# Gate and up projections of the FFN as a seven-product block scheme in float32

### Which function is being tuned?

```python
mix = (m_a * y_a + m_b * y_b) @ w_out
x = x + ga1 * rmsnorm(mix, g_post_mix)
h = rmsnorm(x, g_pre_ffn) * (1 + sc2) + sh2
f = (jax.nn.silu(h @ w_ff_gate) * (h @ w_ff_up)) @ w_ff_down
x = x + ga2 * rmsnorm(f, g_post_ffn)
```

### Which lines change?

The up stage takes gate over up as a 2 x 2 block matrix (rows: gate and up columns of one unit; columns: the lower and the upper four of the 8 feature tiles), and the tokens as the other one (two halves of 528). Instead of eight block products it forms seven, and sums of blocks before and after them. Each product is 2 x 4 matmuls of 264 columns into a pair of PSUM banks; the four pairs are used in turn. VectorE forms three token sums once, and GpSimd a fourth; for each unit GpSimd forms four weight sums of 128 x 512 and one product of 128 x 528, ScalarE one copy and two sigmoids, and VectorE seven additions with an operand in PSUM and three products in SBUF, all of 128 x 528. Two sets of ring slots alternate between units. The room for the sums is found by writing `x2T` to DRAM at the start of the stage, one tile at a time, and reading it back in the down stage; the last eight hidden units go where `x2T` lay. The slots of the down weights are reordered, and the mix stage loads ahead the weights of one unit in place of two.

```diff
     m.x2T = m.zT[:, 0:KD, :]
-    m.guT = m.big[:, KD * T:(KD + KF) * T].rearrange("p (u t) -> p u t", t=T)
+    m.products = m.big[:, KD * T:2 * KD * T]
+    m.x2late = m.products.rearrange("p (u t) -> p u t", t=T)
+    m.fore = m.big[:, 2 * KD * T:(KD + KF) * T].rearrange("p (u t) -> p u t", t=T)
+    m.aft = m.big[:, 0:KD * T].rearrange("p (u t) -> p u t", t=T)
+    m.x2_kept = nc.dram_tensor("x2_kept", (P, KD, T), F32, kind="Internal").ap()
...
-            for hh in range(2):
-                for c, w in enumerate(("w_ff_gate", "w_ff_up")):
-                    sp.dma_start(m.ring[:, 2 + 2 * hh + c], w_block(I[w][0], hh * P)).then_inc(m.w_in[2 + 2 * hh + c], 16)
+            for c, w in enumerate(("w_ff_gate", "w_ff_up")):
+                sp.dma_start(m.ring[:, 4 + c], w_block(I[w][0], 0)).then_inc(m.w_in[4 + c], 16)
...
+HALF = T // 2
+NH = HALF // 2
+FORE = KF - KD
...
+class Quarters:
+
+
+    def __init__(self, m, raw, sums):
+        a, b = m.ring[:, raw[0]], m.ring[:, raw[1]]
+        self.slots = raw
+        self.a11, self.a12, self.a21, self.a22 = a[:, 0:4, :], a[:, 4:8, :], b[:, 0:4, :], b[:, 4:8, :]
+        self.s1, self.s2, self.s4 = sums
+        self.s3 = self.a21
+
+
 def stage_ffn_up(m, I, O):
 
     nc, ps = m.nc, m.ps
...
+    l0 = m.loads
+    quarter = lambda a: a.rearrange("p (k n) -> p k n", n=P)
+    sets = [Quarters(m, (4, 5), (m.ring[:, 3, 0:4, :], quarter(m.acc[:, 0:512]), m.ring[:, 3, 4:8, :])),
+            Quarters(m, (0, 1), (m.ring[:, 2, 0:4, :], m.ring[:, 2, 4:8, :], quarter(m.acc[:, 512:1024])))]
...
+    b11, b12 = m.hT[:, 0:4, 0:HALF], m.hT[:, 0:4, HALF:T]
+    b21, b22 = m.hT[:, 4:8, 0:HALF], m.hT[:, 4:8, HALF:T]
+    W4 = 4 * HALF
+    t1, t2, t4 = [m.products[:, W4 * i:W4 * (i + 1)].rearrange("p (k t) -> p k t", t=HALF) for i in range(3)]
+    t3 = b12
+    spare = [m.products[:, 3 * W4 + HALF * i:3 * W4 + HALF * (i + 1)] for i in range(4)]
+    spare += [m.rest[:, HALF * i:HALF * (i + 1)] for i in range(5)]
+    two = lambda a: a.rearrange("p (n t) -> p n t", t=NH)
+    p, a, s11 = [[two(spare[2 * i + hh]) for hh in range(2)] for i in range(3)]
+    c11, c22, s12 = [two(x) for x in spare[6:9]]
+    wide = lambda b: ps[:, 2 * b:2 * b + 2, 0:NH]
+    SLOT = (0, 1, 2, 3, 0, 1, 2), (3, 0, 1, 2, 3, 0, 1)
...
+    phases = [(0, FORE // 2, m.fore), (FORE, KD // 2, m.aft)]
+
+    def one(pe, rows, cols, b):
+        for n in range(2):
+            ins = product(pe, ps[:, 2 * b + n, 0:NH], rows, lambda k: cols[:, k, n * NH:(n + 1) * NH])
+        ins.then_inc(made, 1)
...
-            with sp.Fori(1, IT) as it:
+            for c, w in enumerate(("w_ff_gate", "w_ff_up")):
+                sp.dma_start(m.ring[:, c], w_block(I[w][0], P)).then_inc(m.w_in[c], 16)
+            for k in range(KD):
+                sp.dma_start(m.x2_kept[:, k], m.x2T[:, k]).then_inc(kept, 16)
+            with sp.Fori(1, KF // 2) as it:
                 for hh in range(2):
+                    sp.wait_ge(made, it * 14 + (7 * hh - 7))
                     for c, w in enumerate(("w_ff_gate", "w_ff_up")):
-                        slot = 2 + 2 * hh + c
-                        sp.wait_ge(m.w_used, it * 4 + (u0 + 2 * hh + c - 3))
+                        slot = sets[hh].slots[c]
                         sp.dma_start(m.ring[:, slot], dyn_block(I[w][0], it * 2 + hh)).then_inc(m.w_in[slot], 16)
             for u in range(2):
+                sp.wait_ge(made, 7 * (KF - 1 + u))
                 for c in range(3):
-                    slot = 3 * u + c
-                    if slot >= 2:
-                        sp.wait_ge(m.w_used, u0 + 2 * KF - 4 + slot - 2 + 1)
-                    load_down(sp, m, I, u, c, slot)
+                    load_down(sp, m, I, u, c)
 
...
-            with pe.Fori(0, IT) as it:
...
+            for u0, n_it, _ in phases:
+                with pe.Fori(0, n_it) as it:
+                    for hh in range(2):
+                        q, u, b = sets[hh], u0 + hh, SLOT[hh]
+
+                        pe.wait_ge(m.w_in[q.slots[0]], it * 16 + 16 * (l0[q.slots[0]] + u0 // 2 + 1))
+                        pe.wait_ge(joined, it * 20 + (10 * u + (6, 5)[hh]))
+                        one(pe, q.a11, b11, b[0])
+
+                        pe.wait_ge(joined, it * 20 + (10 * u + (9, 5)[hh]))
+                        one(pe, q.a12, b21, b[1])
+
+                        pe.wait_ge(left, it * 8 + (4 * u + 2))
+                        pe.wait_ge(right, 2)
+                        pe.wait_ge(joined, it * 20 + (10 * u + (9, 6)[hh]))
+                        one(pe, q.s2, t2, b[2])
+
+                        pe.wait_ge(joined, it * 20 + (10 * u + 9))
+                        one(pe, q.s1, t1, b[3])
+
+                        pe.wait_ge(left, it * 8 + (4 * u + 3))
+                        pe.wait_ge(right3, 1)
+                        pe.wait_ge(copied, it * 6 + (3 * u + 1))
+                        one(pe, q.s3, t3, b[4])
+
+                        pe.wait_ge(left, it * 8 + (4 * u + 4))
+                        pe.wait_ge(joined, it * 20 + (10 * u + 11))
+                        one(pe, q.s4, b22, b[5])
+
+                        pe.wait_ge(m.w_in[q.slots[1]], it * 16 + 16 * (l0[q.slots[1]] + u0 // 2 + 1))
+                        pe.wait_ge(right, 3)
+                        pe.wait_ge(joined, it * 20 + (10 * u + 12))
+                        one(pe, q.a22, t4, b[6])
...
+            for u0, n_it, _ in phases:
+                with act.Fori(0, n_it) as it:
+                    for hh in range(2):
+                        u = u0 + hh
+
+                        act.wait_ge(made, it * 14 + (7 * u + 1))
+                        act.activation(p[hh], wide(SLOT[hh][0]), ACT.Copy).then_inc(copied, 1)
+                        act.wait_ge(joined, it * 20 + (10 * u + 11))
+                        act.activation(s11[hh], c11, ACT.Sigmoid).then_inc(copied, 1)
+                        act.wait_ge(joined, it * 20 + (10 * u + 16))
+                        act.activation(s12, a[hh], ACT.Sigmoid).then_inc(copied, 1)
...
-            dve.sem_inc(bank, 3)
...
+            dve.sem_inc(joined, 10)
+            dve.tensor_tensor(t1, b12, b11, ALU.subtract).then_inc(right, 1)
+            dve.wait_ge(right, 1)
+            dve.tensor_tensor(t2, b22, t1, ALU.subtract).then_inc(right, 1)
+            dve.wait_ge(right, 2)
+            dve.tensor_tensor(t4, b21, t2, ALU.subtract).then_inc(right, 1)
+            for u0, n_it, to in phases:
+                if u0:
+                    dve.wait_ge(kept, 16 * KD)
+                with dve.Fori(0, n_it) as it:
+                    for hh in range(2):
...
+                        def joined_ge(j):
+                            dve.wait_ge(joined, it * 20 + (10 * u + 10 + j))
+
+                        made_ge(2)
+                        dve.wait_ge(copied, it * 6 + (3 * u + 1))
+                        dve.wait_ge(gated, it * 2 + (u + 1))
+                        dve.tensor_tensor(c11, p[hh], wide(b[1]), ALU.add).then_inc(joined, 1)
+                        made_ge(3)
+                        dve.tensor_tensor(p[hh], p[hh], wide(b[2]), ALU.add).then_inc(joined, 1)
+                        made_ge(4)
+                        joined_ge(2)
+                        dve.tensor_tensor(a[hh], p[hh], wide(b[3]), ALU.add).then_inc(joined, 1)
+                        made_ge(5)
+                        dve.tensor_tensor(p[hh], p[hh], wide(b[4]), ALU.add).then_inc(joined, 1)
+                        joined_ge(4)
+                        dve.tensor_tensor(c22, p[hh], wide(b[3]), ALU.add).then_inc(joined, 1)
+                        made_ge(6)
+                        dve.tensor_tensor(a[hh], a[hh], wide(b[5]), ALU.add).then_inc(joined, 1)
+                        dve.wait_ge(copied, it * 6 + (3 * u + 3))
+                        dve.tensor_tensor(s12, s12, a[hh], ALU.mult).then_inc(joined, 1)
+                        joined_ge(7)
+                        dve.tensor_tensor(f[:, 1], s12, c22, ALU.mult).then_inc(joined, 1)
+                        made_ge(7)
+                        dve.tensor_tensor(p[hh], p[hh], wide(b[6]), ALU.add).then_inc(joined, 1)
+                        joined_ge(9)
+                        dve.wait_ge(gated, it * 2 + (u + 2))
+                        dve.tensor_tensor(f[:, 0], s11[hh], p[hh], ALU.mult).then_inc(joined, 1)
+
+        @block.gpsimd
+        def _(pool):
+            pool.sem_inc(gated, 1)
+            def sums(q, n, load, it=None):
+                at = (lambda k: 4 * n + k) if it is None else (lambda k: it * 8 + (4 * n + k))
+                for s in q.slots:
+                    if it is None:
+                        pool.wait_ge(m.w_in[s], 16 * (l0[s] + load))
+                    else:
+                        pool.wait_ge(m.w_in[s], it * 16 + 16 * (l0[s] + load))
+                pool.tensor_tensor(q.s1, q.a21, q.a22, ALU.add).then_inc(left, 1)
+                pool.wait_ge(left, at(1))
```

(106 more changed lines are left out.)

### What does the profiler show before the change?

The page is one execution under the profiler, slowest core; times in us unless marked ns, Lnnn a source line. Parts: engine busy times, 40 slices in busy tenths (PEclk is TensorE's granted clock), DMA queues, the critical chain, the costliest instruction groups (busy, mean ns, idle before and its releaser), DMA issues. The chain is left out here.

```text
span 2728.2 us, 28121 instructions
## 1 busy us (share of the span) xinstructions
PE 2453.3 (90%) x10868; PEld 1608.9 (59%) x10868; DVE 588.9 (22%) x1186; ACT 413.1 (15%) x865; POOL 269.1 (10%) x307
## 2 busy tenths in 40 slices
PE   4879999566888888899999998799999999999995
PEld 3756666455534555566666565466666666666663
DVE  3121000543222665500000013511111111000005
ACT  1231000212111555500000001300000000000001
POOL 4100000101212111110000013100000000000002
PEclk8989999776798999999999999899999999999997
DMA  6431110202463000011101021011111112111101
GB/s 182 130 96 39 39 39 23 65 17 64 130 188 105 1 2 1 1 47 24 46 23 46 16 94 46 14 33 32 45 31 46 31 33 60 33 36 37 35 13 64
DMA packets 209599, 136.77 MB, mean 50 GB/s; under 512 B 33701, under 2 KB 201159, under 8 KB 209456
## 3 DMA queue, kind: packets, MB, share of 16 engines
q1 hardware_dynamic: 193376, 104.09, 13.9%
q0 software_dynamic: 7568, 29.46, 3.4%
q10 hardware_dynamic: 8576, 2.16, 0.4%
HBM read 127.47 MB, written 12.39 MB: 51 GB/s over the span
## 5 line engine op out<-in xcount | busy, mean ns | idle before, releaser
L181 PE MATMUL ps<-hT,ring 128*128 128x352 f32 x3936 | 1177.3, 461 | 22.2 <-DVEq L2464 14.5
L181 PEld LDWEIGHTS ps<-hT,ring 128*128 128x128 f32 x3936 | 751.3, 191 | 443.7 <-DVEq L2464 14.6
L181 PE MATMUL ps<-big,ring 128*128 128x352 f32 x1824 | 546.8, 461 | 7.0 <-DVEq L2346 4.2
L181 PEld LDWEIGHTS ps<-big,ring 128*128 128x128 f32 x1824 | 347.9, 191 | 202.1 <-DVEq L2346 4.8
L2470 DVE TENSOR_TENSOR big<-big,ps 128x352 f32<-128x352 f32 x66 | 34.5, 522 | 550.9 <-ACT big L2460 550.9
L2460 ACT ACTIVATE big<-ps 128x352 f32<-128x352 f32 x66 | 30.7, 465 | 582.7 <-PE ps L181 582.7
L205 PE MATMUL ps<-ring,conditions 128*9 128x256 f32 x384 | 99.2, 417 | 2.6 <-DMA ring<-in_w_ada 2.6
L1833 PE MATMUL ps<-ident,big 128*128 128x128 f32 x560 | 86.2, 286 | 14.2 <-ACT big L1916 11.0
L2167 DVE TENSOR_TENSOR big<-big,ps 128x352 f32<-128x352 f32 x48 | 22.9, 518 | 323.5 <-ACT big L2153 323.5
L1812 PE MATMUL ps<-big 64*128 64x512 f32 (+3 forms) x384 | 75.5, 502 | 17.2 <-ACT big L1898 13.0
L1898 ACT ACTIVATE big<-ps,big 128x640 f32<-128x640 f32 (+7 forms) x128 | 88.6, 705 | 8.3 <-DVE big L1951 7.6
(11 more groups left out here) (376 smaller groups left out, 1790.9 us busy)
## 6 DMA issues: line engine op xcount, KB each, us to landing
ring<-in_w_in SPq DMA_DIRECT2D x34, 512.0 KB, 3.9
ring<-in_w_ada POOLq DMA_DIRECT2D x28, 512.0 KB, 5.6
ring<-in_w_ff_gate SPq DMA_DIRECT2D x22, 512.0 KB, 4.0
ring<-in_w_ff_up SPq DMA_DIRECT2D x22, 512.0 KB, 3.9
ring<-in_w_ada SPq DMA_DIRECT2D x20, 512.0 KB, 7.4
ring<-in_w_ff_down SPq DMA_DIRECT2D x16, 512.0 KB, 3.6
big<-in_cache_slc_kv SPq DMA_DIRECT2D x48, 128.0 KB, 3.6
big<-in_cache_cmp_kv POOLq DMA_DIRECT2D x32, 128.0 KB, 2.9
```

The source lines that it names most:

```text
L181: ins = pe.matmul(out, w[:, k, :], rhs(k), start=first and k == 0, stop=last and k == nk - 1)
```

### How fast was the old version?

| what | value |
|---|---|
| median of 3 runs | 2723.43 us |
| profiled execution: its own time, its span | 2729.75 us, 2728.2 us |
| mean granted TensorE clock | 0.944 of full speed |
| busy TensorE matmul | 2453.3 us (90%) |
| busy TensorE weight load | 1608.9 us (59%) |
| busy VectorE | 588.9 us (22%) |
| busy ScalarE | 413.1 us (15%) |
| busy GpSimd | 269.1 us (10%) |
| DMA | 136.77 MB, mean 50 GB/s |

### Did it help?

Change in run time: -2.6%.

The changed kernel takes 2653.46 us (median of 4 runs, 2648.69 to 2655.65) against 2723.06 us for the kernel before (4 runs, 2722.48 to 2730.35): ratio 0.9736, 95% interval [0.9714, 0.9758], 69.6 us less. The forecast was 2651 us, 2642 to 2670.

A forecast was written before the change was run, and what follows sets the result against it. The prediction took TensorE to bound the up stage, its matmul row busy 100 of 100 us. From 2723 us it took 77 us for the removed product and added 5 us given back: 2651 us, range 2642 to 2670.

The forecast's parts named there:

- 77 us for one product in eight: Up stage: removing one block product in eight takes 77 us off TensorE's path, with 0.84 ns per column and record.
- both of the prediction's sums, 621 and 544 us: Up stage matmuls: before, 2112 records at 0.294 us take 621 us; after, 2464 records at 221 ns take 544 us.
- records of 126 columns: Up stage: weight loads should not hold shorter records, since 126 columns with the same 128x128 weights took 115 ns.
- ten VectorE operations at 8 to 9 us and five GpSimd operations at 8 us: Each up-stage unit: added VectorE work of 8 to 9 us and GpSimd work of 8 us has room in 24.7 us.
- the strongest way to slower: Up stage: TensorE stands 0.78 us after each of 154 products, 120 us against 77, near 2766 us; slower overall 0.03.
- The residual's way to DRAM and back: Residual transfers: 4.3 MB out and back go beside matmuls.
- Two microseconds at the start: Up stage start: about 2 us given back, as the second token sum (4 to 8 us) must follow within two products (7 us).
- Three microseconds for waits: Up stage: about 3 us given back for three times as many waits of TensorE.
- 5 us of its 77: Up stage: about 2 us at the start and about 3 us for waits, given back from the 77 us won.

### Why was the prediction right?

The main cause is that TensorE streams seven block products in place of eight in a stage in which it never stood: the matmuls of the up stage ("the up products") went from 626.83 to 550.31 us, 76.5 us less. Put back as one repeated product in each unit of 128 hidden columns, with all else of the new scheme left in place, the eighth took 78.3 us and the kernel 2730.15 us, against 2724.86 us for the kernel before in the same series (ratio 1.0016).

- **Columns set the price.** The prediction took 77 us for one product in eight, from the 294 ns of a record with 352 columns scaled to 264. Measured: 76.5 us. Eight products streamed in blocks of 264 columns without any sums took 628.8 us, against 626.8 us in blocks of 352, so the gain came from fewer columns and not from the shape of the matmuls. The 294 ns were slightly low: 340 records in 100 us count those cut at both ends of the stretch, and at full clock a record takes 295.8 ns. That puts both of the prediction's sums, 621 and 544 us, about 4 us too low, and drops out of their difference.

- **Weight loads do not hold the shorter records.** The prediction argued this from records of 126 columns with weights of the same size, at 115 ns each. In the stage after, weight loads are busy 85 of 100 us and the matmuls 100 of 100.

- **The added work is hidden.** The prediction priced ten VectorE operations at 8 to 9 us and five GpSimd operations at 8 us of a unit's 24.7 us. They cost less: 0.70 us for an addition with an operand in PSUM and 0.71 us for a product in SBUF, 7.1 us in all, and 6.4 us on GpSimd (1.27 us for each of its four sums of weight blocks). With VectorE's additions and nearly all of GpSimd's weight sums done twice, the up products took 550.35 us in place of 550.31. So the strongest way to slower, TensorE standing after each product until VectorE has emptied its banks (2766 us), was not near. The residual's way to DRAM and back left no wait: TensorE waited for no transfer in the stage, and from the mean squares behind the down stage on, where the residual is added, the kernel took 42.45 us against 43.99.

- **Two microseconds at the start were not given back.** The prediction feared that the second token sum (a sum of blocks of the activations) would come after the first two products. It was ready at 1744.86 us and the weight sum beside it at 1745.99 us, while the third product started at 1748.44 us. The margin was helped by TensorE itself: for its first 6 us the granted clock was 0.69 (before the change it was 0.69 there too), and the two products took 9.0 us in place of the 7.1 us that two take at full clock. At full clock the third product's turn would have come at 1746.5 us, half a microsecond behind the weight sum.

- **Three microseconds for waits were the wrong name for a smaller cost.** The prediction gave back 3 us because TensorE waits three times as often. At full clock a record of 264 columns takes 222.5 ns, where three quarters of the 295.8 ns of 352 columns would be 221.9: 0.6 ns x 2464 = 1.6 us. Over the whole stage a record takes 550.31/2464 = 223.3 ns, and it takes the same 223.3 ns with eight products in blocks of 264, where TensorE has 6 waits a unit in place of 15. The cost is that of cutting the columns into more records, not of waiting.

- **Not foreseen: the boundary behind the stage.** Three loads issued after the last product stretch TensorE's idle time from 2.81 to 3.73 us; with these loads issued behind the boundary it was 2.78 us. The first 6 us of the down stage run at half clock: 11 records in 6.05 us, where 21 took 6.21 us before. Idle time and down stage together give back 3.9 us. The last 40 records of TensorE return 1.5 us of it: they took 4.59 us at a granted clock of 1.00, against 6.13 us at 0.74 before. What decides the clock at either place stays open.

- **That the total is so close is in part luck.** The forecast gave back 5 us of its 77, for a late sum and for waits. Measured, the products fall 0.5 us short of 77 and the boundary with what follows takes 2.4 us, 2.8 us in all (0.48 + 2.36) and for other reasons. From the start of the up stage on, the profiled kernel is 74.2 us shorter (988.05 to 913.89 us), where 72 was forecast; the medians differ by 69.6 us, and the interval of their ratio is 66 to 78 us. The part ahead of the stage varies by more than these small terms: the kernel before and the one in blocks of 264 columns have the same program up to there, and their up stages began at 1740.15 and 1732.83 us.

### What carries over to other kernels?

Where matmul records fill a stage without a gap and the engines for sums have most of it free, a scheme that trades one block product in eight for additions can be worth nearly that eighth, as here (76.5 of 626.8 us); price it from the record's duration and ask only whether each sum ends before its product's turn. Doubling the hidden work in one run and putting the saved work back in another shows both halves of such a claim directly. Look at the boundary behind the shortened stage as well: here three loads issued after the last product took 2.47 us to issue, and TensorE stood for 3.73 us in place of 2.78.

### What did the runs show of the hardware?

**VectorE and GpSimd stand in each other's way in SBUF.** At the start of the stage, the rows of both engines in the timeline after:

```profile
1739.17 2.36 DVE L2529 TENSOR_TENSOR big<-hT 128x2112 f32<-128x2112 f32 x1 [0.94 <-PEq L2808]
...
1739.20 3.44 POOL L2583 TENSOR_TENSOR ring<-ring 128x512 f32<-128x512 f32 x1 [2.18 <-POOLq L2808]
...
1741.56 3.30 DVE L2531 TENSOR_TENSOR big<-hT,big 128x2112 f32<-128x2112 f32 x1
1742.72 3.27 POOL L2585 TENSOR_TENSOR acc<-ring 128x512 f32<-128x512 f32 x1
1744.89 3.31 DVE L2533 TENSOR_TENSOR big<-hT,big 128x2112 f32<-128x2112 f32 x1
1745.95 3.38 POOL L2586 TENSOR_TENSOR ring<-ring 128x512 f32<-128x512 f32 x1
...
1749.30 1.27 POOL L2588 TENSOR_TENSOR ring<-ring,acc 128x512 f32<-128x512 f32 x1
```

A weight sum that takes 1.27 us alone takes 3.3 to 3.4 us, and each ends 1.1 us after the VectorE pass beside it (1742.64 after 1741.53, 1745.99 after 1744.86, 1749.33 after 1748.20): it runs when the pass is over. The transfers of that time are not the reason: the sum at 1749.30 us took 1.27 us while the DMA engines moved 416 GB/s, and the one before it 3.38 us at 415 GB/s. VectorE's second and third pass take 0.9 us longer than the first, as they in turn stand behind GpSimd. The Trainium skill says so, in "SBUF — State Buffer", section "SBUF: two separate sides": the port pair that the two engines share is an exclusive lock held for a whole instruction, which a VectorE operation with two SBUF inputs takes against a GpSimd operation that reads SBUF. This trace agrees, to within 0.2 us: each sum takes up to 1.1 us behind the pass, a little less than its 1.27 us. Additions with an operand in PSUM kept their 0.70 us in the run with the sums done twice, with GpSimd busy 46 us of 100.

**A record has a small fixed cost.** TensorE's rows from 1800 to 2300 us, at full clock, of the kernel before and of the one with eight products in blocks of 264 columns:

```profile
1799.70 500.71 PE L181 MATMUL ps<-hT,ring 128*128 128x352 f32 x1692
...
1799.83 500.34 PE L181 MATMUL ps<-hT,ring 128*128 128x264 f32 x2248
```
